# Layer 1's first projection unit is woven into the transposes of its input, and its first weights are loaded and split earlier

## The edit

In layer 1 alone, ScalarE evicts every group into `op_hi` and only the even groups into `hf`; VectorE evicts the odd groups into `hf` and does all the subtractions, and GpSimd has none. TensorE runs the first unit (weight tiles 0 and 1) in a function of its own: four groups are transposed, and then the three products of group `k` stand around the transposes of group `k + 4`. For that, step 0 of layer 1 is unrolled on TensorE, and its loop runs steps 1 to 3. The loads of layer 1's first three weight tiles are issued ahead of the stores of layer 0's output; ScalarE splits the first two tiles ahead of the last of layer 0's four square roots, and the last token tile of layer 0's output projection takes its tiles in another order (28, 31, 29, 30), so that two weight buffers are read for the last time sooner. Layer 0's input stage keeps its form.

```diff
 # SyncE
+            sp.wait_ge(pro_used.sem, 4 * KT - PRO_RING + NRAW)
             for l, s in enumerate(layers):
-                if l == 0:
-                    sp.wait_ge(pro_used.sem, 4 * KT - PRO_RING + NRAW)
-                else:
-                    sp.wait_ge(layers[l - 1].raw_used.sem, layers[l - 1].raw_used.at(W_OUT, CT))
...
+                        if l == 0 or step or n >= NRAW:
+                            raw_load(l, step, n)
...
                 if l < DEPTH - 1:
+                    sp.wait_ge(s.raw_used.sem, s.raw_used.at(W_OUT, CT))
+                    for n in range(NRAW):
+                        raw_load(l + 1, 0, n)
                     for t in range(ST):
                         sp.wait_ge(s.xn.sem, t + 1)
                         sp.dma_start(xn_v[:, t, :], z[:, t, :]).then_inc(x_io.sem, 16)
 # GpSimd
-                for k in range(KT):
-                    if k == FIRST_SPLIT[l]:
+                if l:
+                    split_lo(0, 0)
+                    split_lo(1, 0)
+                for k in range(0 if l else KT):
+                    if k == FIRST_SPLIT:
                         split_lo(0, 0)
                         split_lo(1, 0)
 # ScalarE
+            def first_splits(s):
+                for n in range(NHL):
+                    act.wait_ge(s.raw_in[n].sem, 16)
+                    act.wait_ge(s.hi_used.sem, NHL)
+                    act.activation(w_hi[:, n, :], raw[:, n, :], ACT.Copy).then_inc(s.hi_done.sem, 1)
+                for n in range(NHL):
+                    act.wait_ge(s.mm_done.sem, NHL)
+                    act.activation(w_lo[:, n, :], raw[:, n, :], ACT.Copy, scale=-1.0).then_inc(s.neg_done.sem, 1)
...
                 for k in range(KT):
-                    if k == FIRST_SPLIT[l]:
+                    if l == 0 and k == FIRST_SPLIT:
                         split_hi(0, 0)
                         split_hi(1, 0)
                     act.wait_ge(s.h_bank.sem, k + 1)
                     act.wait_ge(s.hs.sem, 1 if l else k // 4 + 1)
-                    if k >= 2:
-                        act.wait_ge(s.op_lo.sem, k - 1)
                     scale, shift = hs[:, 0, k:k + 1], hs[:, 1, k:k + 1]
                     act.activation(op_hi[:, k, :], bank[3 + k % 4][:, :], ACT.Identity, scale=scale, bias=shift)\
                         .then_inc(s.op_hi.sem, 1)
+                    if l and k % 2:
+                        continue
+                    if k >= 2:
+                        act.wait_ge(s.op_lo.sem, k - 1)
                     act.activation(hf[:, k % 2, :], bank[3 + k % 4][:, :], ACT.Identity, scale=scale, bias=shift)\
                         .then_inc(s.hf_done.sem, 1)
...
                 for t in range(ST):
+                    if l < DEPTH - 1 and t == ST - 1:
+                        first_splits(layers[l + 1])
                     act.wait_ge(s.var.sem, t + 1)
 # TensorE
-                pe.sem_inc(s.mm_done.sem, NHL)
-                pe.sem_inc(s.hi_used.sem, NHL)
-                if l:
-                    pe.wait_ge(layers[l - 1].xn.sem, ST)
-                    channels(s, range(KT))
+                if l == 0:
+                    pe.sem_inc(s.mm_done.sem, NHL)
+                    pe.sem_inc(s.hi_used.sem, NHL)
...
+                def channel(k):
+                    if k >= 4:
+                        pe.wait_ge(s.op_hi.sem, k - 3)
+                        if k % 2:
+                            pe.wait_ge(s.hf_odd.sem, (k - 5) // 2 + 1)
+                        else:
+                            pe.wait_ge(s.hf_done.sem, (k - 4) // 2 + 1)
+                    for t in range(ST):
+                        mm = pe.transpose(bank[3 + k % 4][:, P * t:P * (t + 1)], z[:, t, P * k:P * (k + 1)], ident[:, :])
+                    mm.then_inc(s.h_bank.sem, 1)
+
+                def first_unit():
+                    pe.wait_ge(layers[l - 1].xn.sem, ST)
+                    for k in range(4):
+                        channel(k)
+                    pe.wait_ge(s.hi_done.sem, s.hi_done.at(2))
+                    for k in range(KT):
+                        n, j = k // KH, k % KH
+                        w = slice(P * j, P * (j + 1))
+                        pe.wait_ge(s.op_hi.sem, k + 1)
+                        pe.matmul(bank[0][:, :], w_hi[:, n, w], op_hi[:, k, :], start=k == 0, stop=False)
+                        if j == 0:
+                            lo_ready(n, 0)
+                        if k + 4 < KT:
+                            channel(k + 4)
+                        pe.wait_ge(s.op_lo.sem, k + 1)
+                        mm = pe.matmul(bank[0][:, :], w_hi[:, n, w], op_lo[:, k, :], start=False, stop=False)
+                        if j == KH - 1:
+                            mm.then_inc(s.hi_used.sem, 1)
+                        mm = pe.matmul(bank[0][:, :], w_lo[:, n, w], op_hi[:, k, :], start=False, stop=k == KT - 1)
+                        if j == 0:
+                            mm.then_inc(s.raw_used.sem, 1)
+                        if j == KH - 1:
+                            mm.then_inc(s.mm_done.sem, 1)
+
-                with pe.Fori(0, CT) as ct:
+                def step(ct, begun=False):
...
-                    for n in range(HALF):
+                    if begun:
+                        first_unit()
+                    for n in range(2 if begun else 0, HALF):
...
+                if l:
+                    step(0, True)
+                with pe.Fori(1 if l else 0, CT) as ct:
+                    step(ct)
...
-                    for n in range(BY_TOKENS, W_OUT):
+                    if l < DEPTH - 1 and t == ST - 1:
+                        mm.then_inc(layers[l + 1].hi_used.sem, NHL)
+                    for n in (28, 31, 29, 30) if t == ST - 1 else range(BY_TOKENS, W_OUT):
                         if t == 0:
                             pe.wait_ge(s.raw_used.sem, s.raw_used.at(n + 1, CT))
                         mm = out_mm(n, t, op_hi, out_lo)
+                        if l < DEPTH - 1 and t == ST - 1 and n == W_OUT - 1:
+                            mm.then_inc(layers[l + 1].mm_done.sem, NHL)
 # VectorE, layer 1
+                    dve.wait_ge(s.hs.sem, 1)
+                    for k in range(KT):
+                        if k % 2:
+                            dve.wait_ge(s.op_hi.sem, k + 1)
+                            if k > 1:
+                                dve.wait_ge(s.op_lo.sem, k - 1)
+                            ts(hf[:, 1, :], bank[3 + k % 4][:, :], hs[:, 0, k:k + 1], MUL, hs[:, 1, k:k + 1], ADD)\
+                                .then_inc(s.hf_odd.sem, 1)
+                            dve.wait_ge(s.hf_odd.sem, k // 2 + 1)
+                        else:
+                            dve.wait_ge(s.hf_done.sem, k // 2 + 1)
+                        dve.wait_ge(s.op_hi.sem, k + 1)
+                        tt(op_lo[:, k, :], hf[:, k % 2, :], op_hi[:, k, :].bitcast(F32), SUB).then_inc(s.op_lo.sem, 1)
```

More of the change, by code:

```diff
@@ L53 @@
 NRAW, NHL = 3, 2
-FIRST_SPLIT = (12, 12)
+FIRST_SPLIT = 12
 W_OUT = 32
@@ L302, in trunk @@
             s.hf_done = signal("hf_done" + n)
+            s.hf_odd = signal("hf_odd" + n) if l else None
             s.op_hi = signal("op_hi_done" + n)
@@ L378, in _, with raw_load @@
             sp.dma_start(bias_d.rearrange("h p t -> p h t"), work[:, 8:16, :]).then_inc(bias_io.sem, 16)
+            def raw_load(l, step, n):
+                s, at = layers[l], step * P + COLUMN[UNITS[n // 2]] * BR
+                sp.wait_ge(s.raw_used.sem, s.raw_used.at(n + 1 - NRAW, step))
+                sp.dma_start(raw[:, n % NRAW, :].rearrange("p (k n) -> p k n", k=KH),
+                             w_in_v[l, :, (n % 2) * KH:(n % 2 + 1) * KH, at:at + P])\
+                    .then_inc(s.raw_in[n % NRAW].sem, 16)
+            sp.wait_ge(pro_used.sem, 4 * KT - PRO_RING + NRAW)
             for l, s in enumerate(layers):
-                if l == 0:
-                    sp.wait_ge(pro_used.sem, 4 * KT - PRO_RING + NRAW)
-                else:
-                    sp.wait_ge(layers[l - 1].raw_used.sem, layers[l - 1].raw_used.at(W_OUT, CT))
                 def s5_loads(step):
@@ L1008, in out_mm @@
                     c, i = n // 8, n % 8
+                    last = W_OUT - 2 if c == 3 and t == ST - 1 else 8 * c + 7
                     for j in range(2):
@@ L1016, in out_mm @@
                                        start=i == 0 and j == 0 and x is op_hi and w is out_hi,
-                                       stop=i == 7 and j == 1 and w is out_lo)
+                                       stop=n == last and j == 1 and w is out_lo)
                     return mm
@@ L1063, in _ @@
                         out_mm(n, t, op_hi, out_hi)
-                        out_mm(n, t, op_lo, out_hi)
-                    for n in range(BY_TOKENS, W_OUT):
+                        mm = out_mm(n, t, op_lo, out_hi)
+                    if l < DEPTH - 1 and t == ST - 1:
+                        mm.then_inc(layers[l + 1].hi_used.sem, NHL)
```

(1 more changed line is left out.)

## What the kernel has to compute

```python
for l in range(DEPTH):                                    # DEPTH = 2
    ada = cond @ w_ada[l] + b_ada[l]
    shift, scale, gate = jnp.split(ada, 3, axis=-1)
    h = x * (1.0 + scale[:, None]) + shift[:, None]
    proj = h @ w_in[l]                                    # 2048 x 6144
    pa, pb, pc, pd = jnp.split(proj, [4 * BR, 8 * BR, 10 * BR], axis=-1)
    ...
    y = jnp.concatenate([y_a, y_b, y_c, y_d], axis=-1) @ w_out[l]
    x = layer_norm(ALPHA * x + (1.0 + gate[:, None]) * y, ln_g[l], ln_b[l])
```

## Baseline

| what | value |
| --- | --- |
| median of 3 executions | 1792.09 us (1791.9 to 1792.15) |
| the profiled execution: its own time | 1796.57 us |
| the profiled execution: span of the trace | 1794.8 us |
| granted TensorE clock, mean over the span | 0.962 |
| busy: TensorE matmul (PE) | 1666.7 us, 93% |
| busy: TensorE weight load (PEld) | 1294.2 us, 72% |
| busy: VectorE (DVE) | 1219.8 us, 68% |
| busy: ScalarE (ACT) | 774.2 us, 43% |
| busy: GpSimd (POOL) | 233.3 us, 13% |
| chain that ended last: PE / DVE / DMA / ACT | 84% / 8% / 4% / 2% |

### One profiled run, no edit

The page is one execution under the profiler, slowest core; times in us unless marked ns, Lnnn a source line. Parts: engine busy times, 40 slices in busy tenths (PEclk is TensorE's granted clock), DMA queues, the critical chain, the costliest instruction groups (busy, mean ns, idle before and its releaser), DMA issues.

```text
span 1794.8 us, 23025 instructions
## 1 busy us (share of the span) xinstructions
PE 1666.7 (93%) x7527; PEld 1294.2 (72%) x7527; DVE 1219.8 (68%) x2338; ACT 774.2 (43%) x1022; POOL 233.3 (13%) x281
## 2 busy tenths in 40 slices
PE   2339999999999999999998999999999999999995
PEld 1327778777777777768886777877877777776884
DVE  5884894796688479657862576488468558743758
ACT  2125554653544555421127554554555464532120
POOL 2132111111111111000005111111111111100000
PEclk9559999999999999999997999999999999999998
DMA  7999889989988988858736788978988888855322
GB/s 255 369 349 254 212 208 241 231 222 229 222 223 209 237 227 213 237 166 292 224 121 178 178 187 205 221 185 188 218 198 195 198 203 193 186 166 206 134 95 104
DMA packets 322942, 376.05 MB, mean 210 GB/s; under 512 B 27064, under 2 KB 224032, under 8 KB 319784
## 3 DMA queue, kind: packets, MB, share of 16 engines
q1 hardware_dynamic: 294632, 272.36, 47.2%
q0 software_dynamic: 28224, 102.77, 31.9%
HBM read 261.81 MB, written 10.51 MB: 152 GB/s over the span
## 4 chain that ended last, share of the span: by engine, by line
PE 84%; DVE 8%; DMA 4%; ACT 2%; SPq 1%; issue 1%; POOL 0%; DVEq 0%; ACTq 0%; POOLq 0%
PE bank L970 19%; PE bank L977 19%; PE bank L971 18%; PE bank L1014 18%; DMA w_lo<-raw 3%; DVE work L1337 3%; DVE ada_acc L1337 2%; PE bank L860 2%; PE bank L994 2%; PE bank L890 1%; DVE y_t L1337 1%; PE bank L916 1%; PE bank L904 1%; PE bank L868 1%; PE bank L878 1%
## 5 line engine op out<-in xcount | busy, mean ns | idle before, releaser
L970 PE MATMUL bank<-op_hi,w_hi 128*128 128x512 f32 x1536 | 617.6, 402 | 0.0
L971 PE MATMUL bank<-op_lo,w_hi 128*128 128x512 f32 x1536 | 602.4, 392 | 0.0
L977 PE MATMUL bank<-op_hi,w_lo 128*128 128x512 f32 x1536 | 382.7, 391 | 7.4 <-DMA w_lo<-raw 7.4
L604 ACT ACTIVATE w_hi<-raw 128x1024 fp32r<-128x1024 f32 x196 | 207.8, 1060 | 399.1 <-PE bank L971 248.5
L970 PEld LDWEIGHTS bank<-op_hi,w_hi 128*128 128x128 f32 x1536 | 290.3, 189 | 94.2 <-issue 34.3
L977 PEld LDWEIGHTS bank<-op_hi,w_lo 128*128 128x128 f32 x1536 | 288.1, 188 | 71.6 <-DMA w_lo<-raw 12.2
L971 PEld LDWEIGHTS bank<-op_lo,w_hi 128*128 128x128 f32 x1536 | 290.4, 189 | 59.9 <-issue 1.9
L556 POOL DMA_DIRECT2D w_lo<-raw x196 | 170.9, 872 | 1056.2 <-ACT w_lo L607 1037.1
L607 ACT ACTIVATE w_lo<-raw 128x1024 fp32r<-128x1024 f32 x196 | 206.9, 1055 | 92.8 <-PE bank L977 92.7
L1337 DVE SCALAR_TENSOR_TENSOR ada_acc<-ada_in,cond,ada_acc 128x512 f32<-128x512 f32 (+1 forms) x234 | 181.5, 776 | 66.8 <-DMA ada_in<-in_w_ada 46.9
L744 ACT ACTIVATE w_hi<-raw 128x1024 fp32r<-128x1024 f32 x56 | 59.5, 1062 | 233.2 <-PE bank L1014 215.6
(11 more groups left out here) (226 smaller groups left out, 1568.5 us busy)
## 6 DMA issues: line engine op xcount, KB each, us to landing
w_lo<-raw POOLq DMA_DIRECT2D x196, 512.0 KB, 5.1
raw<-in_w_in SPq DMA_DIRECT2D x192, 512.0 KB, 4.4
ada_in<-in_w_ada SPq DMA_DIRECT2D x256, 256.0 KB, 4.4
raw<-in_w_out SPq DMA_DIRECT2D x64, 512.0 KB, 4.1
raw<-in_w_ada SPq DMA_DIRECT2D x27, 512.0 KB, 7.2
ada_in<-in_w_ada SPq DMA_DIRECT2D x18, 512.0 KB, 7.6
rot<-in_w_ada SPq DMA_DIRECT2D x10, 512.0 KB, 7.1
bias_t<-in_w_ada SPq DMA_DIRECT2D x9, 512.0 KB, 7.5
```

Source lines behind the costliest of these rows:

```text
L604: act.activation(w_hi[:, n % NHL, :], raw[:, n % NRAW, :], ACT.Copy).then_inc(s.hi_done.sem, 1)
L970: pe.matmul(o, w_hi[:, n % NHL, w], op_hi[:, k, :], start=k == 0, stop=False)
L971: mm = pe.matmul(o, w_hi[:, n % NHL, w], op_lo[:, k, :], start=False, stop=False)
L977: mm = pe.matmul(o, w_lo[:, n % NHL, w], op_hi[:, k, :], start=False, stop=k == KT - 1)
```

## Forecast, written ahead of the run

TensorE was to limit layer 1's input stage: 28.6 us of transposes and matmuls, 4 for adding DMAs, 1 for handoffs and slow clock, 33.6 against 46.2, saving 12.6; kernel 1779.5 us, range 1774.5 to 1785.0.

## On the chip

New time over old: 0.9927, so faster.

| | before | after |
| --- | --- | --- |
| median of 4 executions each | 1792.12 us (1791.9 to 1794.87) | 1779.98 us (1777.95 to 1780.45) |
| ratio, 95% interval | | 0.9927 [0.9909, 0.9944] |
| the profiled execution: its own time / span | 1796.57 / 1794.8 us | 1780.09 / 1778.1 us |

The change saves 12.1 us between the medians.

What follows compares the result with a forecast made beforehand.

Steps and rivals of the forecast that it cites:

- TensorE would become the limit: Layer 1's input stage: TensorE needs 2.5 us for two channel groups, ScalarE and VectorE about 2.1 us each.
- VectorE's three operations for two groups: Evictions and subtractions in layer 1's input stage: three operations near 0.69 us each, 2.1 us for two groups.
- A group's transposes: TensorE, layer 1's input stage: four transposes at full clock, half of 1.11 us, 0.55; 6.6 us for 12 groups.
- The matmuls of 0.23 us: TensorE, layer 1's input stage: 48 matmuls of the first unit and 48 of tiles 2 and 3, 11.0 us each.
- tiles 2 and 3 would cost 4 us of waiting: End of layer 1's input stage: adding DMAs of 5 to 8 us only partly hidden, 4 us added.
- The sum: Layer 1's input stage from 952.50 us to tile 3's end: 33.6 us against 46.2, 12.6 us saved.
- The rival: Woven unit and tile 2: clock stays at half level, stage 50.7 us, kernel 1796.6; slower by over 0.2% given 0.03.

## Afterwards

### Why the prediction was right

The prediction was that the kernel would go from 1792.1 to 1779.5 us, since TensorE, freed from a chain of evictions on ScalarE and GpSimd, would become the limit of layer 1's input stage. The kernel took 1779.98 us.

**The main cause** is that the chain of ScalarE's double evictions and GpSimd's subtractions no longer paces that stage. It advanced two channel groups in 2.97 us; after the change TensorE itself advances them in 2.28 us, doing the first unit's products meanwhile. The largest single part is the engine split: put alone into the kernel before, it shortened the pair of groups to 1.99 us and the kernel to 0.9949 of its time [0.9931, 0.9967], 9.1 of the 13.1 us that the ratio 0.9927 of the whole change makes of 1792 (the medians lie 12.1 apart). With the old evictions alone put back into the kernel after, it took 7.2 us more. So the largest part is not the one that the change is named after. GpSimd's subtraction of 128x512 took 1.28 us, VectorE's 0.69. The Trainium skill, page "GPSIMD Engine Reference", section "Engine selection", sends elementwise work to VectorE and puts GpSimd at about half its speed for two inputs; the trace agrees, at 1.28 against 0.69 us.

**The parts don't add up.** The stage took 50.4 and 46.8 us in two traces of the kernel before, 42.8 with the early weights alone, 38.5 with the engine split alone, 38.8 with both, and 34.2 with the weave on top. With TensorE's old order, the early weights add nothing clear to the engine split (0.9949 of the time before without them, 0.9944 with them): the matmuls wait for the last transposes anyway, which end 15.1 and 15.8 us after the last normalisation. The weave shortened the time only beside both others. With the evictions left on ScalarE and GpSimd it changed the time by nothing (0.9967 with it, 0.9966 without). With the weights left late the kernel was no faster than before (1.0012 [1.0000, 1.0024]): after four groups TensorE's order puts the first product, and then the wait for the first tile's rest, ahead of the next transposes; the four banks had been evicted by 952.5 us, 6 us after the last normalisation, but TensorE went on only 17.1 us after it.

Beside both others the weave took the ratio from 0.9944 to 0.9927, with intervals that overlap, and the stage from 38.8 to 34.2 us. That is less than the 11 us of the first unit's products that it hides: with the products between them the groups advance in 2.28 us a pair and not in 1.99, and TensorE then waits 1.84 us for tile 2's adding DMA, where the kernel without the weave waits for nothing from its last transposes to the end of tile 3 (23.0 us).

**That TensorE would become the limit, with the others close behind** was right: the chain of waits is TensorE alone for 16 us, and between 952 and 960 us VectorE and ScalarE are busy 98% of the time (7.82 and 7.81 of 8 us). VectorE's three operations for two groups, taken as 2.1 us, took 2.09, though its eviction is 0.80 and not 0.69. A group's transposes had been taken as half of their slow time, 0.55 us; they took 0.44, which makes 1.3 us over 12 groups. The matmuls of 0.23 us held.

**That tiles 2 and 3 would cost 4 us of waiting** was too much: TensorE waited 1.84 us for tile 2's adding DMA, which took 4.59 us instead of 7.96, and not for tile 3's. Of the 5 to 8 us that the prediction gives such DMAs, its rows show only the 7.96; between 940 and 1010 us of the trace of before they took 4.5 to 8.1 us from issue to landing.

**Two errors cancelled.** The sum starts at 952.50 us of the trace of before, where twelve groups are left; in the trace of after the last normalisation ends 2.17 us earlier, and so does this point. From there the stage was forecast at 33.6 us and took 980.39 - (952.50 - 2.17), or 30.1. The 46.2 us that it was set against came from one trace, and a second trace of the same kernel has a stage that is 3.6 us shorter. By that second trace both were too long by about as much, 3.6 and 3.5 us. So the traces promise 16.2 us from the first, 12.6 from the second. The medians gave 12.1. That the forecast came within 0.5 us of the kernel's time is luck; two traces can't say which stage is the usual one.

**The rival**, that the clock stays at its lower level through the woven unit, didn't come. The granted clock was 0.50 from 946.2 to 949.9 us, while TensorE did the first four groups of transposes (3.63 us), and 1.00 from 952 us to the end of the stage. Of the woven part only the first product (0.43 us) and one group of transposes (0.73 us) ran slowly.

**Between the spans** there are 16.7 us: 16.2 from the stage, 2.2 from the time ahead of it, and 1.6 given back at the head of layer 1's output projection, where the same 144 matmuls took 33.14 us in the trace of before and 34.75 in that of after. Neither of the last two is shown to come from the change. The point at which the last normalisation ends moved by 7.1 us between two traces of the kernel before itself. The 144 matmuls took 33.1 us in six of the eight traces and 34.8 in two, and these two are of the only kernels that have both the early weights and the weave (the kernel after, and the one with the old evictions put back). With one trace of each that can be chance; whether the change makes a slow start of that projection more likely is open.

### What to carry to other kernels

When several parts of a change remove the same wait, undo each one and also try each alone: here two parts were worth 9.1 and 6.1 us alone, and together (10.0) hardly more than the larger. Interleaving matmuls with the production of their inputs shortened this stage much only where the producers kept up with TensorE and the first weights were already in place; without them the same order of instructions was worth nothing, or took the whole gain back. A stage's length from one trace is a sample: take a second trace before a difference is built on it. How far the execution lies from the median doesn't say whether the stage is a usual one: here the execution with the shorter stage, at 1799.80 us, was the longer of the two.

### What the runs showed of the hardware

TensorE's clock is part of the scatter between executions. Behind a wait of 3.14 us for tile 2's DMA the next eight products took 3.78 us in one trace of before, at a granted clock of 0.50 (the 1.2 GHz level) from 988.3 to 992.0 us; behind one of 2.50 us they took 2.12 us in the other, at 1.00. At the head of layer 1's output projection TensorE was idle for 1.5 us in both traces below, but the granted clock of the stretch was 1.00 before (first fence) and 0.91 after (second):

```profile
1581.00:1600.00 19.00, 17.51 (x77) 14.29 (x77) 12.17 (x20) 10.32 (x17) 0.86 (x1) 1.00 0.70 206
```

```profile
1562.70:1581.70 19.00, 17.51 (x70) 14.06 (x70) 11.76 (x19) 10.00 (x17) 0.86 (x1) 0.91 0.64 189
```

A TensorE that is busy without a gap isn't always at the higher clock. In the trace of after it ran 32 products with one output column each (128x1) from 941.75 to 946.2 us, and then transposes, without idling; the granted clock was 1.00 from 938 to 941.75 us, 0.75 from there to 946.2 and 0.50 from 946.2 to 949.9.

Transfers of one size took different times. The adding DMA of tile 2, 512 KB, took 7.96 and 7.35 us in the two traces of before, while the queue of the loads moved another 0.78 and 0.79 MB, and 4.54 to 4.59 us in the three kernels with the weave, while that queue moved nothing. No run separates this from what else differs between those kernels. The 512 KB load of tile 1 behind the output's stores took 8.03 us, where the same transfers had a median of 4.4 us over the kernel before.

VectorE's eviction of 128x512 from PSUM with scale and shift took 0.80 us, longer than its subtraction of two such tiles in SBUF (0.69) and as long as ScalarE's eviction (0.78).
